# A mixture-of-experts stage: all row groups gated or added at a phase's end before the next chunk's weight copies

**Profiler page.** The page is one execution under the profiler, slowest core; times in us unless marked ns, Lnnn a source line. Parts: engine busy times, 40 slices in busy tenths (PEclk is TensorE's granted clock), DMA queues, the critical chain, the costliest instruction groups (busy, mean ns, idle before and its releaser), DMA issues.

```text
span 3079.1 us, 70494 instructions
## 1 busy us (share of the span) xinstructions
PE 2840.3 (92%) x27226; PEld 2034.7 (66%) x27226; DVE 1670.0 (54%) x5070; ACT 1172.8 (38%) x3189; POOL 0.2 (0%) x4
## 2 busy tenths in 40 slices
PE   9989999989988988898889889988899998999998
PEld 7858887867554555555545556444588887657887
DVE  5642004574566666666666674775577643554321
ACT  3121002221565666666656663254222310243210
POOL 0000000000000000000000000000000000000000
PEclk9999999998999999999999999999999999999999
DMA  5444434364799999999999992200122212211441
GB/s 219 168 178 166 156 143 150 137 247 140 241 331 328 334 335 331 332 332 334 331 323 333 331 319 90 68 28 15 64 87 82 96 42 89 103 42 69 151 151 69
DMA packets 205871, 576.23 MB, mean 187 GB/s; under 512 B 6496, under 2 KB 6624, under 8 KB 179040
## 3 DMA queue, kind: packets, MB, share of 16 engines
q1 hardware_dynamic: 205536, 571.72, 53.3%
HBM read 570.65 MB, written 1.05 MB: 186 GB/s over the span
## 4 chain that ended last, share of the span: by engine, by line
PE 56%; DMA 22%; DVE 14%; issue 3%; ACT 3%; DVEq 1%; SPq 1%; ACTq 0%
PE P L539 30%; DMA ring<-ws_moe 21%; PE P L647 13%; DVE arena L2087 4%; PE P L1038 2%; DVE ring L2087 2%; PE P L712 1%; PE P L589 1%; PE P L722 1%; DVE small L1731 1%; PE P L792 1%; DVEq L2084 1%; PE P L731 1%; DMA ring<-ws_b 1%; PE P L989 1%
## 5 line engine op out<-in xcount | busy, mean ns | idle before, releaser
L539 PE MATMUL P<-arena,ring 128*128 128x256 f32 (+1 forms) x1728 | 438.4, 414 | 8.2 <-ACT arena L1338 7.8
L539 PEld LDWEIGHTS P<-arena,ring 128*128 128x128 f32 x1728 | 326.7, 190 | 111.7 <-issue 60.8
L1038 PE MATMUL P<-arena 128*32 128x256 f32 x6496 | 371.1, 380 | 7.6 <-DMA arena<-ws_moe 6.7
L1038 PE MATMUL P<-ring,arena 128*32 128x256 f32 x4256 | 275.9, 408 | 75.0 <-DMA ring<-ws_moe 73.7
L539 PE MATMUL P<-X_sb,ring 128*128 128x256 f32 x1504 | 334.9, 383 | 3.3 <-ACT X_sb L1294 1.6
L539 PEld LDWEIGHTS P<-X_sb,ring 128*128 128x128 f32 x1504 | 287.4, 192 | 45.9 <-issue 3.1
L1038 PEld LDWEIGHTS P<-arena 128*32 128x32 f32 x6496 | 212.2, 110 | 148.8 <-DMA arena<-ws_moe 10.9
L2087 DVE COPY arena<-ring 128x256 f32 x1008 | 211.6, 289 | 143.1 <-DMA ring<-ws_moe 137.7
L1539 ACT ACTIVATE arena<-ring 128x256 f32 x672 | 215.5, 404 | 170.3 <-DMA ring<-ws_moe 162.8
L1038 PEld LDWEIGHTS P<-ring,arena 128*32 128x32 f32 x4256 | 147.6, 117 | 187.0 <-DMA ring<-ws_moe 86.2
L2087 DVE COPY arena<-arena 128x256 f32 x1008 | 211.6, 289 | 73.7 <-DMA arena<-ws_moe 63.3
(11 more groups left out here) (417 smaller groups left out, 3473.5 us busy)
## 6 DMA issues: line engine op xcount, KB each, us to landing
ring<-ws_moe SPq DMA_DIRECT2D x84, 2048.0 KB, 14.2
arena<-ws_moe SPq DMA_DIRECT2D x84, 2048.0 KB, 15.7
ring<-ws_b SPq DMA_DIRECT2D x137, 1024.0 KB, 4.8
ring<-ws_a SPq DMA_DIRECT2D x67, 1024.0 KB, 4.9
cst_sb<-cst SPq DMA_DIRECT2D x1, 1664.0 KB, 10.1
X_sb<-xT SPq DMA_DIRECT2D x1, 1024.0 KB, 5.0
X_sb<-ctxT SPq DMA_DIRECT2D x1, 1024.0 KB, 4.9
out<-Y SPq DMA_DIRECT2D x2, 512.0 KB, 2.6
```

The source lines that it names most:

```text
L539: ins = nc.tensor.matmul(bank(i, n), blockap(s, b % SLOT), rhs(kk), start=kk == 0, stop=kk == k - 1)
L1038: ins = nc.tensor.matmul(acc(g // 2)[BR * j:BR * (j + 1), g % 2], x[:, b * BR:(b + 1) * BR], weights_of(b), start=k == 0, stop=last and kk ...
```

**Timings so far.**

| what | value |
|---|---|
| time, median of 3 | 3089.62 us |
| profiled execution: time, span | 3080.92 us, 3079.1 us |
| TensorE matmuls busy | 2840.3 us (92%) |
| VectorE busy | 1670.0 us (54%) |
| ScalarE busy | 1172.8 us (38%) |
| transfers `ring<-ws_moe`, `arena<-ws_moe` | 84 and 84, 2048.0 KB each, median 14.2 and 15.7 us from issue to landing |
| chain that ended last: `DMA ring<-ws_moe` | 21% |
| chain that ended last: VectorE copies, line 2087, into `arena` and into `ring` | 4% and 2% |

**Task.**

```python
def moe_swiglu(x, w_router, w1, w3, w2):
    ...
    def expert_block(args):
        xb, e = args
        h = jax.nn.silu(xb @ w1[e]) * (xb @ w3[e])
        return h @ w2[e]

    y = lax.map(expert_block, (x_blocks, block_expert)).reshape(rows, D)
    y = y * gate_pad[:, None].astype(y.dtype)
    out = jnp.zeros((n_tok + 1, D), y.dtype).at[tok_pad].add(y)[:n_tok]
    return out.reshape(B, T, D)
```

**Change tried.** At the start of a chunk that follows the end of a phase, ScalarE applied silu to row group 0, made its copies of the first unit, and then applied silu to groups 1 and 2; VectorE did likewise with its products or additions. Now both handle all three row groups before the wait for the chunk's weights and before the first copy. One place per kernel (`flips_first`, the down phase straight after the last up phase) had that order already. Nothing else changes: the instructions are the same, in another order on two engines.

```diff
@@ ScalarE
                         if ended:
-                            for b in range(NB if flips_first(c) else 1):
+                            for b in range(NB):
                                 silu(ph - 1, b)
                         act.wait_ge(sem(f"moe_w{c % 2}"), 32 * (c // 2 + 1))
                         for kk in range(CK):
                             u = CK * c + kk
-                            if kk == 1 and ended:
-                                if flips_first(c):
-                                    store_flip(up_index(ph - 1))
-                                else:
-                                    silu(ph - 1, 1)
-                                    silu(ph - 1, 2)
+                            if kk == 1 and ended and flips_first(c):
+                                store_flip(up_index(ph - 1))
                             if u >= 3:
                                 unit_over(act, u - 3)
@@ VectorE
                         if ended:
-                            for b in range(NB if flips_first(c) else 1):
+                            for b in range(NB):
                                 take_rows(ph - 1, b)
                         dve.wait_ge(sem(f"moe_w{c % 2}"), 32 * (c // 2 + 1))
                         for kk in range(CK):
                             u = CK * c + kk
-                            if kk == 1 and ended and not flips_first(c):
-                                take_rows(ph - 1, 1)
-                                take_rows(ph - 1, 2)
                             if u >= 3:
                                 unit_over(dve, u - 3)
```

**Forecast.** The prediction took the even buffer's loop of transfer, copies and next issue to bound the expert stage. Of 41 x 0.98 = 40 us it counted half, about 20 us, after losses to longer transfers and odd-chunk delays: 3069 us, range 3050 to 3090.

**Effect.** New time over old: 0.9896, so faster.

The kernel after took 3055.32 us (median, 3053.93 to 3059.8) against 3088.98 us before: a ratio of 0.9896, 95% interval 0.9878 to 0.9913, so 33.7 us faster.

A forecast was written before the change was run, and what follows sets the result against it.

The forecast's parts named there:

- the loop of landing, copies, issue and landing: Expert stage, even buffer: transfer of about 16 us, then some 9 us of copies per pair of chunks, is the path.
- The saving of a chunk: Even chunks after a phase's end: 0.98 us of silu and products moves into idle time; 41 x 0.98 = 40 us.
- half of it lost to longer transfers: Even transfers: DMA engines nearly always busy, part of earlier issue becomes longer transfer; half of 40, about 20 us, counted.
- a sign of this in hand: DMA rate falls from about 390 to 253 or 259 GB/s, once 164, just after even issues; earlier issue worth something.
- The odd down chunks: About 14 chunks: VectorE waits for TensorE before copying, additions delay the first unit; 0.7 us each, 10 us at worst.
- The way it could have ended slower: Phase ends: TensorE, waiting for first copies, is the pace; 55 at about 0.7 us cost 38 us, 3128; slower 0.15.

**Why the prediction was right, and where its size was off.**

**What bounds the stage.** Chunks of 4 MB of weights go in turn into two buffers, the even chunks into one and the odd ones into the other; an up phase has two chunks, a down phase one. The prediction took the loop of landing, copies, issue and landing as the path, with a transfer of about 16 us and copies of about 9 us for a pair of chunks. That held. The main cause of the 33.7 us is that VectorE and ScalarE finish the ended phase's silu, products and additions while they wait for weights, so that the copies end, and the next 4 MB transfer is issued, sooner after each landing: 7.94 us instead of 8.73 at the even chunks that start an up phase, 8.10 instead of 8.96 at even down chunks. Summed over the 41 rounds of the even buffer the two traces differ by 29.6 us in this, and the stage is 26.8 us shorter. When one 0.95 us VectorE instruction was put ahead of the last copies of just these chunks, with the new order kept, the time went from 1.0% under the kernel before to 0.26% above it.

**The saving of a chunk.** The prediction counted 0.98 us at 41 even chunks, 40 us, read from one gap between VectorE's copies. The gap was typical, 0.99 us on average at even up chunks, and it is gone; but the next issue came only 0.79 us sooner there and 0.86 us sooner at down chunks. The first copies now begin 0.10 us later after the landing, and the last unit's copies wait 0.14 us more for TensorE to be done with the buffer that they write. And ScalarE now ends its copies after VectorE at 22 of 26 even up chunks, where it was 1 of 26 before. One of the 41 chunks, the down chunk straight after the last up phase, had the new order already. Summed over the 41 rounds of the traces the copies' part shrank by 29.6 us (380.7 to 351.0), where 40 were counted.

**The step that was mis-sized: half of it lost to longer transfers.** The prediction cut 40 to 20 us, in part for a delay at odd chunks (below), in the main because the DMA engines are shown nearly always busy, so that an earlier issue would become a longer transfer. It hardly did. From issue to landing it is 17.06 us after and 17.01 before at the even up chunks, 16.57 and 16.54 at the even down chunks; summed over the 41 rounds, 690.6 and 689.4 us. So 1.2 us of the 29.6 were lost, not half. Earlier issue became earlier landing, and the rate rose with it, from 327 to 336 GB/s in one and the same 200 us stretch, at a busy share of 0.98 before. The prediction had a sign of this in hand: the rate fell to 164 to 259 GB/s in slices where the next transfer had only just been issued, against about 390 in others, so in those slices the engines could have moved more. Its two sizes were both too large, the saving (40) and the loss (20), and in the difference the one error made up for part of the other: 20 us were forecast, 33.7 measured by the medians and 26.4 between the two profiled executions.

On how to judge this, the Trainium skill, "Perfetto Trace Analysis", section "Identifying the Most-Contended Engine", advises HBM utilization instead of occupancy for DMA, since the 16 engines make occupancy misleading. The traces here agree that occupancy misleads: it was 0.98 to 1.00 before, and the rate still rose by 6 to 11 GB/s, with an occupancy of 1.01 to 1.02.

**The odd down chunks.** The prediction feared 0.7 us of delay at each of 14, 10 us at worst, as VectorE there waits for TensorE before it copies. In the kernel after, the delay is real and small: the first copies begin 0.67 us after landing on average, 0.24 before, and TensorE's waits for VectorE's copies over the whole stage rose from 3.1 to 5.3 us. The copies as a whole end sooner there too: the next issue 8.30 us after landing instead of 8.98. With the change at odd down chunks alone the delay was larger (first copies 1.71 us after landing), and the time did not fall (ratio 1.0010, 1.0000 to 1.0020): the even buffer's loop, unchanged, still set the pace, and a cost of up to 6 us is not excluded. With the change at even chunks alone the time fell by 0.7% (0.9928), with the whole change by 1.0% (0.9896). Whether the odd part adds anything is not shown: the two intervals (0.9912 to 0.9945, 0.9878 to 0.9913) overlap, and most of the difference of the two traces lies at up chunks, where both kernels have the same order.

**The way it could have ended slower.** TensorE, waiting at each phase's end for the first copies, would have had to become the pace. It has more room than that: its matmuls still waited 101.8 us in all for the weights to land (116.0 before). Its share of the chain that ended last rose to 26.6% between 1500 and 1640 us, but between 1100 and 1240 us it is not on that chain.

**Which engine matters.** With ScalarE's silu moved ahead alone, VectorE's order left, the kernel gained 0.33% (0.9967): VectorE no longer waited for silu between its copies, but its products and additions still stood among them, and the issue follows the later of the two engines: VectorE ended its copies 8.37 us after landing at even up chunks, ScalarE 7.88. With the whole change the order is turned round, and ScalarE's copies end 65 of the 83 waits for an issue; a next step would have to shorten those.

**What to carry to other kernels.**

In a loop of two buffers, add up issue to landing and landing to next issue for each buffer: where the sum is the period, work that stands between landing and the next issue, and could be done while waiting for the landing, is worth nearly its length in each round, until another engine's copies end last (here a gap of 0.98 us gave 0.72 us a round). Do not cut such a gain because DMA engines are shown busy; look whether the rate dips right after an issue, and whether issue to landing is the same for transfers issued early and late. Shorten the slower buffer's loop first; the other one alone gave nothing here (ratio 1.0010).

**What the runs showed of the hardware that was not expected.**

- A busy share of 0.98 to 1.00 on the DMA engines, with two 4 MB transfers queued in turn, left room: the rate in a 200 us stretch went from 327 to 336 GB/s when the even transfers were issued 0.8 us sooner after a landing, and slices of 3.5 us reach 403 GB/s.
- The time from issue to landing of a 4 MB chunk hardly changed with how far ahead of the previous landing it was issued: 17.01 us at a lead of 2.79 us (even up chunks before), 17.06 us at a lead of 4.21 us (after), and 17.44 us at 5.93 us (odd up chunks before). Only the longest leads go with longer transfers: in the kernel before, 17.8 us on average at the 17 chunks with a lead of 6 us or more, 16.8 us at the 28 with 2 to 3 us. Whether the lead is the cause there is not shown.
- A VectorE reduction of 768 elements on 128 partitions took 0.95 us, while a copy of 256 takes 0.28 to 0.29 us by itself and 9 of them 1.91 us in a row.
